# Hybrid streaming encoder step: where the gate pass's mixed block is turned, what the gate products wait for, and where the output projection begins

### Which function is being tuned?

```python
p = rmsnorm(x, ln1) @ w_in                       # q,k,v of both branches, f, gA, gB
ya = band_attention(...); yb = forgetting_attention(...)
m = sigmoid(gA) * (ya @ w_br_a) + sigmoid(gB) * (yb @ w_br_b)
h = x + m @ w_out
q = rmsnorm(h, ln2) @ w_pq                       # retrieval queries; top-16 of product keys
y = h + sum_k gate_k * peer_v[idx_k] * gelu(peer_u[idx_k] . xn2)    # 128 experts for each token
```

### What does the change do?

The transpose of pass i-1's mixed block moves from the end of its pass to behind the first gate product of pass i. The gate products wait for VectorE's products, which read their banks (`prod_ready`), where they waited for a count raised after the sum (`mix_read`, now gone). ScalarE takes the first sigmoids of pass i once the sum of pass i-1 is there, and copies the transposed block behind them. The last block is turned within the first chunk of the output projection, after its first two pieces, and the projection begins as soon as the products have read its banks; each of its pieces waits for its own quarter of `mT`. On ScalarE the copy of the last block stands behind the experts' gelu of the last pass.

```diff
-        self.mix_read = sem(f"mix_read_{name}")
@@ TensorE
+                def turn_m(i):
+
+                    for t in range(n):
+                        pe.wait_ge(F.mixed, i * n + (t + 1))
+                        pe.wait_ge(F.m_placed, i * n + (t + 1))
+                        for j in range(HC):
+                            last = pe.transpose(ps[:, 6 + t % 2, j * P:(j + 1) * P], stage[:, t, j * P:(j + 1) * P],
+                                                ident[:, :])
+                        last.then_inc(F.m_turned, 1)
+
                 def gates_and_branches(i, filled=False):
...
                     if not filled:
-                        pe.wait_ge(F.mix_read, i * (2 * n) + n)
+                        pe.wait_ge(F.prod_ready, i * (2 * n) - n)
                         chunk(F, i * 3 + g0, F.xT, 0)
-                        pe.wait_ge(F.mix_read, i * (2 * n) + 2 * n)
+                        turn_m(i - 1)
+                        pe.wait_ge(F.prod_ready, i * (2 * n))
                         chunk(F, i * 3 + (g0 + 1), F.xT, 2)
...
-                    for t in range(n):
-                        pe.wait_ge(F.mixed, i * n + t + 1)
-                        pe.wait_ge(F.m_placed, i * n + t + 1)
-                        for j in range(HC):
-                            last = pe.transpose(...)
-                        last.then_inc(F.m_turned, 1)
...
-                pe.wait_ge(F.m_placed, n * NCH + n)
...
                 for i in range(NCH):
                     if i >= 2:
                         pe.wait_ge(F.h_ready, n * (i - 1))
-                    chunk(F, c0 + OUT + i, F.mT, 2 * (i % 2))
+                    else:
+                        pe.wait_ge(F.prod_ready, 2 * n * NCH - (1 - i) * n)
+                    for s in range(NP):
+                        if i == 0 and s == NP - 2:
+                            turn_m(NCH - 1)
+                        if i == 0:
+                            pe.wait_ge(F.m_placed, n * (s + 2))
+                        part(F, c0 + OUT + i, s, F.mT, KP * s, 2 * (i % 2))
                     if i:
                         turn_h(i - 1)
@@ ScalarE
+                def place_m(i):
+
+                    for t in range(n):
+                        act.wait_ge(F.m_turned, i * n + t + 1)
+                        act.activation(F.mT[:, i * HC:(i + 1) * HC, t * P:(t + 1) * P], blocks(6 + t % 2), ACT.Copy
+                                       ).then_inc(F.m_placed, 1)
+
                 for i in range(NCH):
                     for s in range(2):
                         act.wait_ge(piece_done, i * (3 * NP) + F.after(GATES + s))
-                        act.wait_ge(F.mix_read, i * (2 * n) + n * (s + 1))
+                        if i and s == 0:
+                            act.wait_ge(F.mixed, i * n)
                         for t in range(n):
                             act.activation(F.gate[:, s, t, :], ps[:, 2 * s + t, :], ACT.Sigmoid, scale=scale(t)
                                            ).then_inc(F.proj_read, 1)
+                        if i and s == 0:
+                            place_m(i - 1)
                         experts((PASS_HALVES[i][0] + s) // 2)
                     experts(PASS_HALVES[i][1])
-                    for t in range(n):
-                        act.wait_ge(F.m_turned, i * n + t + 1)
-                        act.activation(F.mT[...], blocks(6 + t % 2), ACT.Copy).then_inc(F.m_placed, 1)
                     experts(PASS_HALVES[i][2])
+                place_m(NCH - 1)
@@ VectorE
-            dve.sem_inc(S.mix_read, 2 * S.n)
-            dve.sem_inc(R.mix_read, 2 * R.n)
...
-                    dve.sem_inc(F.mix_read, 2 * n)
```

More of the change, by code:

```diff
@@ L789, in gates_and_branches @@
                     part(F, i * 3 + (g0 + 2), 3, F.yT[:, 1, :, :], KP, 2, HEADS)
-                    for t in range(n):
-                        pe.wait_ge(F.mixed, i * n + t + 1)
-                        pe.wait_ge(F.m_placed, i * n + t + 1)
-                        for j in range(HC):
-                            last = pe.transpose(ps[:, 6 + t % 2, j * P:(j + 1) * P], stage[:, t, j * P:(j + 1) * P],
-                                                ident[:, :])
-                        last.then_inc(F.m_turned, 1)
                 gates_and_branches(0, True)
@@ L1039, in front @@
                                            ).then_inc(F.proj_read, 1)
+                        if i and s == 0:
+                            place_m(i - 1)
                         experts((PASS_HALVES[i][0] + s) // 2)
                     experts(PASS_HALVES[i][1])
-                    for t in range(n):
-                        act.wait_ge(F.m_turned, i * n + t + 1)
-                        act.activation(F.mT[:, bass.ds(i * HC, HC), t * P:(t + 1) * P], blocks(6 + t % 2), ACT.Copy
-                                       ).then_inc(F.m_placed, 1)
                     experts(PASS_HALVES[i][2])
+                place_m(NCH - 1)
                 def place_h(i):
```

### Where does the old version spend its time?

How to read it: one execution, slowest core, us unless ns; L and a number is a source line. 1 busy time by engine, 2 the same in 40 slices (tenths; PEclk the granted TensorE clock), 3 DMA queues, 4 the chain that set the end, 5 groups by cost and what they waited for, 6 DMA issues and landing times.

```text
span 2835.0 us, 19569 instructions
## 1 busy us (share of the span) xinstructions
PE 2098.1 (74%) x6070; PEld 1056.1 (37%) x6070; DVE 1870.1 (66%) x2615; ACT 500.9 (18%) x1187; POOL 1254.9 (44%) x855
## 2 busy tenths in 40 slices
PE   7999999999999898988899920000341038999996
PEld 3665544444545443333344410000331025444443
DVE  1222000396777757657666899999999998666666
ACT  1212100112222210000001100000995243000000
POOL 2000000023444445435444367776777866454444
PEclk9999999999999999989999965555555568999998
DMA  9777688989999999999999999999999998999999
GB/s 362 282 289 260 211 292 300 309 331 366 367 396 398 402 377 382 409 395 393 411 384 374 409 389 407 407 408 385 383 405 411 422 367 303 409 405 410 409 404 353
DMA packets 271465, 1047.11 MB, mean 369 GB/s; under 512 B 19856, under 2 KB 19856, under 8 KB 203280
## 3 DMA queue, kind: packets, MB, share of 16 engines
q0 software_dynamic: 113792, 697.85, 61.1%
q1 hardware_dynamic: 154880, 343.97, 33.3%
q10 hardware_dynamic: 2704, 4.21, 0.4%
HBM read 1036.50 MB, written 9.45 MB: 369 GB/s over the span
## 4 chain that ended last, share of the span: by engine, by line
PE 39%; DVE 25%; DMA 24%; POOL 5%; issue 5%; ACT 1%; POOLq 0%; SPq 0%; DVEq 0%; ACTq 0%
PE ps L600 34%; DMA yTr<-in_peer_v,fold 12%; DVE bigs L1612 7%; DVE bigr L1612 6%; DMA bigr<-in_w_br_a 4%; DVE hr L1643 3%; POOL bigr L571 3%; DMA bigr<-in_w_out 2%; DMA bigs<-in_peer_v,idxnow 2%; DVE spare L1612 2%; DMA bigr<-in_w_in 2%; DVE pwork L1425 1%; PE ps L661 1%; PE ps L718 1%; DVE bigs L1549 1%
## 5 line engine op out<-in xcount | busy, mean ns | idle before, releaser
L600 PE MATMUL ps<-bigr 128*128 128x512 f32 x1920 | 862.1, 607 | 43.5 <-DMA bigr<-in_w_in 21.7
L600 PEld LDWEIGHTS ps<-bigr 128*128 128x128 f32 x1920 | 368.3, 195 | 497.4 <-issue 442.7
L524 POOL DMA_INDIRECT bigs<-in_peer_u,idxnow x128 | 230.7, 1802 | 551.1 <-DVE bigs L1559 531.8
L600 PE MATMUL ps<-bigr,bigs 128*128 128x512 f32 x896 | 406.1, 608 | 20.3 <-DMA bigr<-in_w_in 16.7
L1643 DVE SCALAR_TENSOR_TENSOR hr<-yTr,fold,hr 128x1024 f32<-128x1024 f32 x205 | 263.5, 1286 | 136.8 <-DMA yTr<-in_peer_v,fold 134.4
L1549 DVE SCALAR_TENSOR_TENSOR bigs<-bigs,acts 128x2048 f32<-128x2048 f32 x128 | 300.9, 2350 | 67.4 <-DMA bigs<-in_peer_v,idxnow 67.1
L1559 DVE SCALAR_TENSOR_TENSOR bigs<-bigs 128x2048 f32<-128x2048 f32 x128 | 293.0, 2290 | 63.8 <-DMA bigs<-in_peer_u,idxnow 62.4
L581 POOL DMA_INDIRECT yTr<-in_peer_v,fold x205 | 219.6, 1071 | 207.0 <-DVE hr L1643 197.6
L1612 DVE SCALAR_TENSOR_TENSOR bigr<-bigr 128x2048 f32<-128x2048 f32 x122 | 275.8, 2288 | 5.9 <-DMA bigr<-in_peer_u,fold 5.2
L571 POOL DMA_INDIRECT bigr<-in_peer_u,fold x122 | 237.4, 1946 | 51.3 <-issue 35.5
L600 PEld LDWEIGHTS ps<-bigr,bigs 128*128 128x128 f32 x896 | 170.5, 195 | 218.5 <-issue 212.3
(11 more groups left out here) (261 smaller groups left out, 2228.8 us busy)
## 6 DMA issues: line engine op xcount, KB each, us to landing
bigr<-in_w_in SPq DMA_DIRECT2D x160, 1024.0 KB
spare<-in_peer_v SPq DMA_DIRECT2D x96, 512.0 KB
bigr<-in_w_out SPq DMA_DIRECT2D x32, 1024.0 KB
bigr<-in_w_pq SPq DMA_DIRECT2D x32, 1024.0 KB
bigr<-in_w_br_a SPq DMA_DIRECT2D x16, 1024.0 KB
bigr<-in_w_br_b SPq DMA_DIRECT2D x16, 1024.0 KB
bigr<-in_peer_v SPq DMA_DIRECT2D x32, 512.0 KB
bigr<-in_ckT_a POOLq DMA_DIRECT2D x2, 2048.0 KB, 9.9
```

Source lines behind the costliest of these rows:

```text
L524: pool.indirect_dma_start(row, None, table[:, :], bass.IndirectOffsetOnAxis(ap=col, axis=0)).then_inc(loaded, 16)
L600: last = mm(ps[:, bank + t, :], src[:, k0 + k, t * P:(t + 1) * P], wring[:, s, k, :], start=(k0 + k == 0), stop=(k0 + k == kt - 1))
```

### How fast was the old version?

| | us |
|---|---|
| median of 3 runs | 2842.61 (2839.32 to 2842.74) |
| span of the profiled execution | 2835.0 |
| PE busy | 2098.1 (74%) |
| VectorE busy | 1870.1 (66%) |
| GpSimd busy | 1254.9 (44%) |
| ScalarE busy | 500.9 (18%) |
| DMA | 1047.11 MB, mean 369 GB/s |

### What happened to the run time?

Change in run time: -0.43%.

| | before | after |
|---|---|---|
| median, us (7 runs each, taken together) | 2841.28 (2837.07 to 2848.83) | 2829.51 (2820.43 to 2835.76) |
| ratio | | 0.9957, 95% interval 0.9942 to 0.9972 |
| span of the profiled execution, us | 2835.0 | 2826.7 |
| PE busy, us | 2098.1 | 2086.0 |

The change makes the kernel 0.43% faster, about 12 us; the interval of the ratio runs from 8 to 16 us.

What follows compares the result with a forecast made beforehand. TensorE was taken to bound the stream tokens' gate pass, while a full DMA limited the prompt's. The terms gave 2842.6 - 6.5 - 0.5 = 2835.6 us, range 2829 to 2841.

Steps and rivals of the forecast that it cites:

- First term, S: Stream tokens' gate pass: TensorE's stops at the turns vanish, 4 x 1.51 + 0.69 = 6.7 us.
- Second term, R: Prompt's gate pass: stops of about 9 us become longer waits for pieces on a full DMA; 0.5 us gained.
- Third step, passing on to the end: Behind the stream tokens' gate pass: everything, pick and gathers too, starts earlier; 6.5 us passed on to the end.
- The step on ScalarE: Last block's copy moves behind a gelu; the output's first chunk waits for its last piece's load anyway, nothing charged.
- strongest way to about 2850 us: Prompt's passes: ScalarE's new order holds back gelus or output projection, some us in five places; slower 0.07.

### Why was the prediction right on the direction and too small on the size?

**Direction and range.** A gain of 7.0 us was forecast, 2835.6 us with a range from 2829 to 2841. Measured were 2829.5 us, 12 us below the kernel before (ratio 0.9957, interval 0.9942 to 0.9972). The range held the time by half a microsecond, which is luck; the interval of the gain, 8 to 16 us, leaves out the 7 us of the forecast.

**Main cause: TensorE no longer stops at a turn in the stream tokens' gate pass.** There TensorE was the bound and the DMA had room (287 GB/s). Before, at each of four turns, TensorE waited 1.51 us for VectorE's last product and sum, and once 0.69 us for ScalarE's copy; now it goes on with the next gate product or with two output pieces, and the block is ready when it gets there. A pass went from 43.5 to 41.64 us, the whole way from the first branch product to the third output piece from 155.8 to 147.7 us. With only this front changed the kernel's time was 0.9965 of that before (interval 0.995 to 0.9981), with only the prompt's front changed 0.9993 (0.9978 to 1.0007). Moving the turn was not enough by itself: with the gate product still waiting for the sum, the stop stood in front of the gate product instead (1.60 us) and a pass took 43.5 us again.

**First term, S: right in mechanism, sized 1.4 us too small.** 4 x 1.51 + 0.69 = 6.7 us were counted from the idle times; 8.1 us were saved. The idle time in a row is not all that a stop costs: about 0.3 us a turn was saved on top ((8.1 - 6.7) / 4), which I put down to the stream of matmuls running empty and filling again. The Trainium skill, "TensorE: Matmul & The Clock Gate", section "Step-by-step: what each phase is for", says that in a stream the drain of one matmul overlaps the filling of the next, and that one standing alone can't hide it. This case's rows agree in kind: the same four transposes were 0.66 us long behind a stop and 0.60 us within the stream, and the time from turn to turn fell by more than the stop.

**Second term, R: the step that failed.** The forecast said that a stop that goes from R's passes becomes a longer wait for the next piece, as the DMA is full, and left 0.5 us. The stops, counted as about 9 us, were 10.1 us in the trace. The stretch from R's first branch product to the end of the output projection's first chunk fell by 5.0 us (409.9 to 404.9), and the three traces with the old order there against the two with the new one differ by 5 to 6 us. The mechanism of paying back is real: with the experts taken out of R's gate pass, the DMA at 161 to 168 GB/s, the new order saved 14.6 us in the same stretch; with them in place 5 to 6 us, while the waits for pieces rose from 36.9 to 52.0 us. But it does not hold at all four turns, as the forecast had it.

**Where a stop is paid back, and where not.** The changed kernel with one wait put back, so that the first gate product of a pass waits for the sum again, has three stops of 2.80 us in R. Its second pass, with a stop, took 102.3 us, the changed kernel's, without, 102.2 us; the third 106.2 and 106.1 us. These two stops were paid back, within the 1 us or so by which traces of the same order differ in a pass. From the first branch product to the first gate product of the second pass it took 32.2 us where the changed kernel took 29.2 us: this stop counted in full. That is 3.0 of the 3.4 us between the two kernels (408.3 and 404.9 us). This goes with a DMA that was not full in the first part; before and after (us, PE, PEld, DVE, ACT, POOL busy, PEclk, DMA share, GB/s):

```profile
1047.60:1078.80 31.20, 29.09 (x65) 12.61 (x65) 12.45 (x13) 2.36 (x4) 6.65 (x5) 0.96 0.76 284
1041.40:1070.70 29.30, 29.26 (x65) 12.87 (x66) 10.40 (x9) 2.43 (x4) 6.65 (x5) 0.94 0.74 273
```

The forecast took the load of the third pass, 0.97 at 388 GB/s, for all of them.

**What stays open in R.** The other 1.6 to 2.9 us lie between the old order (409.9 to 411.2 us) and the kernel with the stops put back in front of the gate products (408.3 us), so they are not the stops in front of these products. They show in the third pass, 108.0 to 109.2 us in the old order and 105.2 to 106.2 us wherever the turn was moved. A likely place is a gap in the DMA inside that pass. GB/s of the kernel before, 1100 to 1300 us, in 40 slices of 5 us:

```profile
GB/s 416 408 419 412 415 415 408 417 409 415 387 404 411 413 405 414 413 399 417 412 415 410 417 414 410 412 416 415 414 412 415 413 413 384 222 206 276 423 417 415
```

For three slices, 1270 to 1285 us, it moved 206 to 276 GB/s. What stood ahead of it, on VectorE and on GpSimd of the kernel before (start, length, [idle before <-releaser]):

```profile
1254.48 2.35 DVE L1549 SCALAR_TENSOR_TENSOR bigs<-bigs,acts 128x2048 f32<-128x2048 f32 x1 [0.85 <-DMA bigs<-in_peer_v,idxnow]
1273.65 1.29 DVE L1380 TENSOR_TENSOR bigr<-ps,bigr 128x512 f32<-128x512 f32 x2 [16.82 <-PE ps L600]
```

```profile
1255.67 1.97 POOL L524 DMA_INDIRECT bigs<-in_peer_v,idxnow  x1 [0.30 <-issue]
1278.15 2.27 POOL L524 DMA_INDIRECT bigs<-in_peer_u,idxnow  x1 [20.51 <-DVE bigs L1559]
```

VectorE had done the experts of this place and stood 16.8 us at the branch product, for which TensorE was late; it freed no row, so GpSimd issued no gather for 20.5 us, and the DMA ran low. In the changed kernel, over the same part of the pass (1094 to 1294 us), VectorE waited 9.3 and 7.4 us at the two products and one slice is low, not three:

```profile
GB/s 405 411 417 412 414 417 406 420 409 417 412 410 421 387 409 414 406 390 418 414 415 411 416 415 413 414 413 412 416 415 408 419 412 395 386 399 382 403 206 430
```

That the shorter gap makes the third pass shorter is a reading of these traces; no run isolates it, and there is one trace of each kernel. The mean rate of the stretch does not settle it either: it was 389 or 390 GB/s in the three kernels with the old order and 396 GB/s in the two with the new one, but 396 GB/s also with the stops put back, at 408.3 us. Another reason is excluded as far as one trace can do it, the gelus that ScalarE holds back behind a sigmoid: taken earlier, with nothing else changed, they removed all 18.6 us of VectorE's waits for them and left the stretch at 410.8 us.

**Third step, passing on to the end.** S's gain was taken as kept. In the profiled executions the changed kernel leads by about 7 us right behind S (after being 1 us late at S's first branch product) and by 6 us at R's gate pass; behind R's stretch the lead is 11.2 us (1457.51 against 1446.35); the difference of the spans at the end is 8.3 us, and of the medians 12 us. Single executions of one kernel differ by up to 20 us, so the traces can't say how much was lost on the way. The interval of the gain, 8 to 16 us, holds 8.1 us from S and 5 to 6 us from R together, and also a part of R's lost on the way.

**The step on ScalarE** held. The forecast charged nothing for the last copy behind a gelu, and named as the strongest way to about 2850 us that ScalarE's new order holds back gelus or the output projection. Neither cost anything that can be seen, and the time did not rise. In the changed kernel the last copy began at 1405.9 us and took 1.1 us, about 5 us ahead of the fourth output piece that needs it (the third began at 1405.15 us and takes 6.9 us), and with the experts out of the way R's stretch had no wait for ScalarE or VectorE after its beginning.

### What carries over to other kernels?

Where TensorE waits for a short chain of other engines on its own last result, put independent products between the producer and the consumer, and free those products' buffers at the last read, not at the end of the chain: with the products put between but their wait left at the chain's end, the stop stayed as long as it was. Count such a stop as its idle time and the refill behind it, and, where the granted clock falls behind it, the slower matmuls too (about 1.7 us behind two of four stops here). Before writing off a saving because "the DMA is full", look at the DMA at each place where a stop goes. Here the first stop of R lay where it moved 273 to 284 GB/s, and 3 us came through; the next two lay in passes at about 400 GB/s, and nothing that can be seen did. A mean over a pass can hide a gap of some microseconds as well.

### What did the runs show of the hardware that was not expected?

A stop of 2.11 us can cost more than its own length by the clock. In the kernel with a nearly free DMA the passes of R were alike but for this: 83.9 us of PE busy at a granted clock of 1.00 in pass 2, 85.6 us at 0.98 in pass 3, where the granted clock was 0.50 (1.2 in place of 2.4 GHz) from 1254 to 1256 us, right behind the stop. In R's stretch with the experts PE was busy 10 us less in the changed kernel for the same matmuls (352.9 against 363.0 us; granted clock 0.96 against 0.93), but with R alone changed it was 358.0 us at 0.94, so that share varies from run to run; it was taken up by the waits for pieces, as the stretch was 404.9 us both times.

Full slices of the DMA, gathers and weights together, ran mostly at 400 to 420 GB/s. The Trainium skill, "DMA: Bandwidth & Descriptors", section "Measured (HBM→SBUF, 128 partitions, SWDGE, issued from GpSimd)", gives 425 GB/s for 16 MB with the pair's other core idle; the slices here agree within a few per cent.
